# Weights of six projections interleaved by 2, 4 or 8 blocks, and three down projections read downwards

## The chip, the core and the metric

The kernel is one program on one core of a Trainium2 chip. The metric is the device time of one execution in microseconds; the median of the executions timed before the change is 1747.53 us.

## The reference, cut to what matters

The reference runs three layers over 512 tokens of width 1024. Each layer ends in the same kind of feed-forward part: an up projection to twice 2816 channels, a causal convolution of width 3 over the tokens, a gate, and a down projection back to 1024.

```
def conv_ffn(x_n, w_up, conv_w, w_down):
    g, u = jnp.split(causal_dwconv(x_n @ w_up, conv_w), 2, axis=-1)
    return (jax.nn.silu(g) * u) @ w_down
```

The third layer has the same form with a bias behind its convolution. In front of these parts stand a short convolution mixer, a latent attention and a mix of three gating and attention branches; the change doesn't touch those.

## The kernel before, in words

All activations lie transposed, channels on the 128 partitions and the 512 tokens along the free dimension. Every weight matrix is cut on the host into blocks of 128 x 128, and eight blocks that follow each other along the contracted dimension make one tile of 128 partitions x 1024 columns (512 KB). `PHASES` lists the matrices in the order in which they are used; `UP0`, `UP1`, `UP2` have 44 tiles each (one tile per 128 output channels, gate and value alternating), `DN0`, `DN1`, `DN2` have 24 (three per 128 output channels: 22 blocks of 128 contracted channels, filled up to 24). `schedule()` numbers tiles and accumulations through.

A tile's way: SyncE loads it into one of four `raw` buffers, ScalarE rounds it to fp32r into `WH` (L554), VectorE or GpSimd subtract to get the rest `WL` (L990, L509), and TensorE multiplies. There are two `WH` and two `WL` buffers. Activations are split in the same way (`XH`, `XL`; in the down projections `HH`, `HL`), and `dot` multiplies one block as three fp32r matmuls into the same PSUM bank: high by high (L1528), high by low (L1529), low by high (L1530). In each the weight block of 128 columns is the stationary operand (loaded by a weight load of its own in the trace) and 512 tokens are the moving operand. `wide` and `two_tiles` run eight blocks of a tile, `down` runs 22 blocks from three tiles; `up` and `down` loop over the tiles, with the block and the phase known when the program is written. Each `UP` stretch so has 44 x 8 x 3 = 1056 matmuls, each `DN` stretch 8 x 22 x 3 = 528. TensorE takes them in the order written; it waits for tiles and for free banks by semaphores, and VectorE empties a bank after its last matmul.

The kernel reads fp32 data with a step in a few places already: in `window_logits`, `FT[rows, 0, r::4]` and `FT[rows, g, r::4]` are stationary operands with a step of four elements (L1934 and L1939, on 64 partitions; plain fp32, which runs each product as two matmuls with a weight load each), and on L1939 the moving operand has that step as well. `token_squares` (L1573) loads 128 contiguous fp32 columns for a moving operand of one column; L1805 loads 128 contiguous fp32 columns on 64 partitions; L1929 multiplies bf16 with 512 moving columns.

Of the kernel before, what the change touches and what calls it, by code (L numbers as in the profile page):

```python
# [25 lines left out]
P = 128  # L26
D = 1024
KD = D // P
S = 512
# [17 lines left out]
BLK = 8  # L47
TILE = BLK * P
RAW = 4
SPL = 2  # L50
# [22 lines left out]
def const_layout():  # L73
# [10 lines left out]
PHASES = (  # L84
    ("A_CH", 16, [1]), ("A_B", 8, [1]), ("A_OUT", 8, [1]),
    ("UP0", 2 * FF, [1]), ("DN0", 24, [0, 0, 1]),
    ("DKV", 3, [1]), ("DQ", 4, [1]), ("UKV", 4, [4]), ("UQ", 6, [2]), ("WO", 8, [1]),
    ("UP1", 2 * FF, [1]), ("DN1", 24, [0, 0, 1]),
    ("IN2", 8, [0, 0, 0, 4]), ("IN2R", 2, [1]), ("IN2F", 12, [1]), ("OUT2", 8, [1]), ("UP2", 2 * FF, [1]), ("DN2", 24, [0, 0, 1]),
)  # L90

def schedule():

    t0, m0, done_t, done_m, steps = {}, {}, [], [], 0
    for name, tiles, ends in PHASES:
        t0[name], m0[name] = len(done_t), len(done_m)
        for i in range(tiles):
            n = ends[i % len(ends)]  # L100
            for _ in range(n):
                steps += 1
                done_m.append(steps)
            steps += n == 0
            done_t.append(steps)
    return t0, m0, done_t, done_m
# [11 lines left out]
def build(nc, w_tiles, ada_tiles, c_in, x_in, vec_in, const_in, rope_in, mask_in, gsgu_in, wsp_in, pos_in, out):  # L118
    T0, M0, DONE_T, DONE_M = schedule()
# [5 lines left out]
    with ctx:  # L125
        def sb(name, shape, dt=F32, stack=ctx, align=32):
            return stack.enter_context(nc.sbuf_tensor(name, shape, dt, align_bytes=align))
# [19 lines left out]
        WH = [sb(f"WH{i}", [P, TILE], F32R, align=LINE) for i in range(SPL)]  # L147
        WL = [sb(f"WL{i}", [P, TILE], F32R, align=LINE) for i in range(SPL)]
# [225 lines left out]
        def block_a(a):  # L374

            return a // 8 * 2 + a % 2, a % 8 // 2
# [1134 lines left out]
        def _(pe):  # L1511
            mm = nc.tensor.matmul

            def tile_ready(t, i=0, per=0):
                s, n = low_done(t)
                pe.wait_ge(s, i * per + n)
# [6 lines left out]

            def dot(bank, t, blk, xh, xl, first, last):

                h = WH[t % SPL][:, blk * P:(blk + 1) * P]
                lo = WL[t % SPL][:, blk * P:(blk + 1) * P]
                mm(bank, h, xh, start=first, stop=False)  # L1528
                mm(bank, h, xl, start=False, stop=False)  # L1529
                return mm(bank, lo, xh, start=False, stop=last)  # L1530

            def wide(t, M, i=0, per=0, before=None, src=(XH, XL), ready=True, within=None):

                if ready:
                    tile_ready(t, i, per)
                bank_free(M, i, per)
                for k in range(KD):
                    if before:
                        before(k)
                    last = dot(ps[M % 4][:, :], t, k, src[0][:, k, :], src[1][:, k, :], k == 0, k == KD - 1)  # L1540
                    if within is not None and k == 5:
                        sum_squares(within)
                last.then_inc(s_pe, 1)

            def two_tiles(t, M, before):

                tile_ready(t)
                tile_ready(t + 1)
                bank_free(M)
                bank_free(M + 1)  # L1550
                for j, k in ((0, 0), (0, 1), (1, 0), (0, 2), (1, 1), (0, 3), (0, 4), (1, 2), (0, 5), (1, 3), (0, 6),
                             (0, 7), (1, 4), (1, 5), (1, 6), (1, 7)):
                    if j == 0:
                        before(k)
                    last = dot(ps[(M + j) % 4][:, :], t + j, k, XH[:, k, :], XL[:, k, :], k == 0, k == KD - 1)
                    if k == KD - 1:
                        last.then_inc(s_pe, 1)
# [38 lines left out]

            def first_tile():

                def half(w, k):
                    return w[0][:, k * P:(k + 1) * P]  # L1600
                pe.wait_ge(s_hi, 1)
                for k in range(KD + 3):
                    if k < KD:
                        pe.wait_ge(s_xh, k + 1)
                        mm(ps[0][:, :], half(WH, k), XH[:, k, :], start=k == 0, stop=False)
                    if 1 <= k <= KD:
                        pe.wait_ge(s_xl, k)
                        mm(ps[0][:, :], half(WH, k - 1), XL[:, k - 1, :], start=False, stop=False)
                    if k == 3:
                        tile_ready(0)  # L1610
                    if k >= 3:
                        last = mm(ps[0][:, :], half(WL, k - 3), XH[:, k - 3, :], start=False, stop=k == KD + 2)
                last.then_inc(s_pe, 1)

            def low_last(t):

                def half(w, k):
                    return w[t % SPL][:, k * P:(k + 1) * P]
                pe.wait_ge(s_hi, t + 1)
                for k in range(KD):  # L1620
                    mm(ps[t][:, :], half(WH, k), XH[:, k, :], start=k == 0, stop=False)
                    mm(ps[t][:, :], half(WH, k), XL[:, k, :], start=False, stop=False)
                tile_ready(t)
                for k in range(KD):
                    last = mm(ps[t][:, :], half(WL, k), XH[:, k, :], start=False, stop=k == KD - 1)
                last.then_inc(s_pe, 1)

            def a_ch(i):
                start = isinstance(i, int)
                for k in range(4):  # L1630
                    if start and k == 0:
                        first_tile()
                    elif start and k == 1:
                        low_last(1)
                    else:
                        if start and k == 2:
                            pe.wait_ge(s_in["const"], 16)
                        if start:
                            tile_ready(T0["A_CH"] + k)
                        else:  # L1640
                            tile_ready(T0["A_CH"] + 4 + k, i - 1, 4)
                        wide(T0["A_CH"] + k, M0["A_CH"] + k, i, 4, within=N_A if start and k == 2 else None, ready=False)
# [33 lines left out]
            def down(f, phase):  # L1676
                def body(i):
                    for k in range(4):
                        M = M0[phase] + k
                        bank_free(M, i, 4)  # L1680
                        for j in range(3):
                            t = T0[phase] + 3 * k + j
                            if isinstance(i, int):
                                tile_ready(t + 12 * i)
                            else:
                                tile_ready(t + 12, i - 1, 12)
                            n = min(BLK, FF - BLK * j)

                            pe.wait_ge(s_hl, FF * f + BLK * j + n)
                            for b in range(n):  # L1690
                                c = BLK * j + b
                                last = dot(ps[M % 4][:, :], t, b, HH[:, c, :], HL[:, c, :], c == 0, c == FF - 1)
                            last.then_inc(s_pe, 1)
                repeat(pe, KD // 4, body, peel=1)
# [94 lines left out]
            for a in range(BLOCKS_A + 4):  # L1789
                if a == 2:  # L1790
                    pe.wait_ge(s_ev, M0["WO"])
                if a < BLOCKS_A and a % 2 == 0:
                    for c in (a, a + 1):
                        h, qb = block_a(c)
                        L, bank = (qb + 1) * P, ps[SB[c % 4]]
# [6 lines left out]
                    for c in (a, a + 1):  # L1802
                        h, qb = block_a(c)
                        L, half, bank = (qb + 1) * P, h % 2 * HD, ps[SB[c % 4]]
# [16 lines left out]
                if 0 <= b:  # L1821
                    h, qb = block_a(b)
# [373 lines left out]
```

## Time and profile before

| | us |
|---|---|
| executions timed (2) | 1747.57 and 1747.50, median 1747.53 |
| profiled execution, span from first to last instruction | 1748.3 |
| TensorE matmuls busy in it | 1723.8 |
| weight loads busy in it | 1393.1 |
| VectorE busy in it | 1136.2 |

The span of the profiled execution is the only time known of it; it stands 0.8 us above the median of the timed ones. Weight loads are a row of their own in the trace and overlap matmuls. The recorded length of a matmul goes on after the next one has begun, so the pace of a stream of matmuls is read from their starts.

### The profile page before, as it was taken

How to read it: one execution, taken by the hardware profiler on the slowest of the kernel's cores; microseconds unless marked ns; L12 is line 12 of the kernel's file. 1: busy time of each engine (PE TensorE's matmuls, PEld its weight loads, DVE VectorE, ACT ScalarE, POOL GpSimd, SP SyncE). 2: the span in 40 equal slices, each digit the busy share in tenths (PEclk: the TensorE clock that was granted, in tenths of full speed). 3: DMA queues.
4: the chain of work that ended last, by engine and by line, in shares of the span. 5: the costliest groups of instructions: out<-in, count | busy, mean ns of one | idle time of the engine just before them, and what ended most of it. 6: DMA issues, size and time to landing. Idle time of an engine off the chain costs nothing.

```text
span 1748.3 us, 21957 instructions
## 1 busy us (share of the span) xinstructions
PE 1723.8 (99%) x7845; PEld 1393.1 (80%) x7845; DVE 1136.2 (65%) x1428; ACT 679.8 (39%) x919; POOL 393.1 (22%) x169
## 2 busy tenths in 40 slices
PE   9999999999999999999999999999999999999998
PEld 6888788888887876878888888888657788888886
DVE  7566777776656886677777676563765677777222
ACT  4123444444333335444444422432563544444221
POOL 2444100000544330210000055444202200000442
PEclk9999999999999999999999999999999999999999
DMA  5233232233664220132222366332201232222232
GB/s 196 97 108 98 91 99 96 98 96 112 226 216 145 97 85 1 61 108 96 96 96 96 122 218 213 137 107 85 72 1 49 77 103 96 96 96 96 97 109 72
DMA packets 52188, 186.34 MB, mean 107 GB/s; under 512 B 5920, under 2 KB 6048, under 8 KB 52128
## 3 DMA queue, kind: packets, MB, share of 16 engines
q1 hardware_dynamic: 51552, 184.34, 31.6%
q10 hardware_dynamic: 576, 1.20, 0.2%
q8 instruction: 39, 0.64, 0.1%
q14 instruction: 21, 0.17, 0.0%
HBM read 183.41 MB, written 2.10 MB: 106 GB/s over the span
## 4 chain that ended last, share of the span: by engine, by line
PE 91%; DVE 5%; ACT 3%; issue 1%; POOL 0%; DMA 0%; DVEq 0%; ACTq 0%; SPq 0%
PE ps L1528 27%; PE ps L1530 27%; PE ps L1529 27%; PE ps L1828 1%; PE ps L1798 1%; PE ps L1713 1%; PE ps L1715 1%; PE ps L1714 1%; DVE RAB L1105 1%; PE ps L1805 1%; DVE acc L907 1%; PE ps L1817 1%; PE ps L1573 0%; PE ps L1939 0%; PE ps L1587 0%
## 5 line engine op out<-in xcount | busy, mean ns | idle before, releaser
L509 POOL TENSOR_TENSOR WL<-raw,WH 128x1024 fp32r<-128x1024 f32 x156 | 382.0, 2449 | 1320.6 <-ACT WH L554 1320.6
L1528 PE MATMUL ps<-XH,WH 128*128 128x512 f32 x1480 | 579.4, 392 | 1.9 <-POOL XL L516 0.9
L1530 PE MATMUL ps<-XH,WL 128*128 128x512 f32 x1480 | 576.0, 389 | 0.0
L1529 PE MATMUL ps<-XL,WH 128*128 128x512 f32 x1480 | 575.9, 389 | 0.0
L554 ACT ACTIVATE WH<-raw 128x1024 fp32r<-128x1024 f32 x291 | 308.4, 1060 | 571.9 <-PE ps L1530 534.0
L1528 PEld LDWEIGHTS ps<-XH,WH 128*128 128x128 f32 x1480 | 277.9, 188 | 63.8 <-issue 2.5
L1530 PEld LDWEIGHTS ps<-XH,WL 128*128 128x128 f32 x1480 | 277.8, 188 | 58.2
L1529 PEld LDWEIGHTS ps<-XL,WH 128*128 128x128 f32 x1480 | 277.9, 188 | 58.0 <-issue 1.0
L1528 PE MATMUL ps<-HH,WH 128*128 128x512 f32 x528 | 205.5, 389 | 0.0
L1529 PE MATMUL ps<-HL,WH 128*128 128x512 f32 x528 | 205.4, 389 | 0.0
L1530 PE MATMUL ps<-HH,WL 128*128 128x512 f32 x528 | 205.4, 389 | 0.0
L990 DVE TENSOR_TENSOR WL<-raw,WH 128x1024 fp32r<-128x1024 f32 x135 | 165.1, 1223 | 32.9 <-ACT WH L554 32.0
L628 ACT ACTIVATE HH<-CU 128x512 f32 (+1 forms) x66 | 41.8, 633 | 210.7 <-DVE CU L1032 137.1
L1528 PEld LDWEIGHTS ps<-HH,WH 128*128 128x128 f32 x528 | 99.1, 188 | 21.0 <-issue 0.3
L1530 PEld LDWEIGHTS ps<-HH,WL 128*128 128x128 f32 x528 | 99.1, 188 | 20.6
L1529 PEld LDWEIGHTS ps<-HL,WH 128*128 128x128 f32 x528 | 99.1, 188 | 20.6
L907 DVE TENSOR_TENSOR acc<-acc,SQ 128x512 f32<-128x512 f32 x59 | 79.3, 1344 | 19.5 <-ACT SQ L603 17.4
L918 DVE SCALAR_TENSOR_TENSOR XL<-X,vec,XH 128x512 fp32r<-128x512 f32 (+1 forms) x32 | 57.6, 1815 | 32.1 <-ACT XH L601 27.0
L965 DVE SCALAR_TENSOR_TENSOR X<-ps,gm,X 128x512 f32<-128x512 f32 x16 | 12.0, 751 | 96.1 <-PE ps L1530 96.1
L961 DVE TENSOR_TENSOR X<-ps,X 128x512 f32 (+1 forms) x32 | 22.1, 691 | 78.2 <-PE ps L1530 78.2
L1002 DVE TENSOR_TENSOR TU<-ps,rb 128x512 f32<-128x512 f32 x44 | 30.4, 692 | 58.9 <-PE ps L1530 58.9
L639 ACT ACTIVATE CG<-CG 128x512 f32<-128x512 f32 x44 | 27.8, 632 | 99.3 <-DVE CG L1012 99.3
(280 smaller groups left out, 1958.0 us busy)
## 6 DMA issues: line engine op xcount, KB each, us to landing
raw<-w_tiles SPq DMA_DIRECT2D x291, 512.0 KB, 3.3
ada<-ada_tiles SPq DMA_DIRECT2D x32, 512.0 KB, 5.6
trig<-ada_tiles SPq DMA_DIRECT2D x16, 512.0 KB, 6.9
X<-x_in SPq DMA_DIRECT2D x4, 512.0 KB, 6.3
out_x<-X SPq DMA_DIRECT2D x8, 256.0 KB, 2.0
RAB<-c_in SPq DMA_DIRECT2D x2, 512.0 KB, 4.6
MK<-mask_in ACTq DMA_DIRECT2D x1, 640.0 KB, 3.8
trig<-rope_in SPq DMA_DIRECT2D x2, 256.0 KB, 2.9
```

What stands on the lines that cost most here:

```text
L509: nc.gpsimd.tensor_tensor(WL[k % SPL][:, :], raw[:, k, :], f32(WH[k % SPL][:, :]), ALU.subtract).then_inc(s_lo, 1)
L554: nc.scalar.activation(WH[t % SPL][:, :], raw[:, slot, :], ACT.Copy).then_inc(s_hi, 1)
L628: nc.scalar.activation(at(HH, jj), CU[:, :], ACT.Copy).then_inc(s_hh, 1)
L639: nc.scalar.activation(CG[:, :], CG[:, :], ACT.Silu, bias=vcol("conv_b", jj) if bias else 0.0)\
L907: v.tensor_tensor(acc[:, :], acc[:, :], SQ[:, k % 2, :], ALU.add).then_inc(s_acc, 1)
L918: v.scalar_tensor_tensor(dst_l, src, g, f32(dst_h), ALU.mult, ALU.subtract).then_inc(sem_l, 1)
L961: ins = v.tensor_tensor(at(X, m), bank, at(X, m), ALU.add)
L990: v.tensor_tensor(WL[t % SPL][:, :], raw[:, t % RAW, :], f32(WH[t % SPL][:, :]), ALU.subtract).then_inc(s_lov, 1)
L1002: ins = v.tensor_tensor(pad[:, 2:S + 2], ps[M % 4][:, :], rb[:, :], ALU.mult)
L1528: mm(bank, h, xh, start=first, stop=False)
L1529: mm(bank, h, xl, start=False, stop=False)
L1530: return mm(bank, lo, xh, start=False, stop=last)
```

## The change

For each of the six phases `LAID` names a step and a direction. The host writes the blocks of a tile in groups of 2 (`UP0`, `DN0`), 4 (`UP1`, `DN1`) or 8 (`UP2`, `DN2`) with their columns interleaved, so that column c of the blocks of a group lie next to each other; `dot` then takes a block as 128 columns with a step of 2, 4 or 8 elements. In the down phases `dot` also takes the moving operand and the bank with a step of -1, from the last token to the first, so that each token's sum lands where it did. Tiles keep their size, and the numbers multiplied are the same.

```
+LAID = {"UP0": (2, 1), "DN0": (2, -1), "UP1": (4, 1), "DN1": (4, -1), "UP2": (8, 1), "DN2": (8, -1)}
+
+def laid(t0, t):
+    for name, tiles, _ in PHASES:
+        if name in LAID and t0[name] <= t < t0[name] + tiles:
+            return LAID[name]
+    return (1, 1)
...
             def dot(bank, t, blk, xh, xl, first, last):
 
-                h = WH[t % SPL][:, blk * P:(blk + 1) * P]
-                lo = WL[t % SPL][:, blk * P:(blk + 1) * P]
+                step, way = laid(T0, t)
+                at_blk = blk // step * step * P + blk % step
+                cols = slice(at_blk, at_blk + (P - 1) * step + 1, step)
+                h, lo = WH[t % SPL][:, cols], WL[t % SPL][:, cols]
+                bank, xh, xl = bank[:, ::way], xh[:, ::way], xl[:, ::way]
                 mm(bank, h, xh, start=first, stop=False)
                 mm(bank, h, xl, start=False, stop=False)
                 return mm(bank, lo, xh, start=False, stop=last)
...
-    def tiles(w, cols=None):
+    def tiles(phase, w, cols=None):
...
-        t = t.reshape(-1, BLK, P, P).transpose(0, 2, 1, 3)
+        step = LAID.get(phase, (1, 1))[0]
+        t = t.reshape(-1, BLK // step, step, P, P).transpose(0, 3, 1, 4, 2)
         return t.reshape(-1, P, TILE)
```

The same indexing is written into `first_tile` and `low_last`, whose tiles 0 and 1 belong to phase `A_CH` and keep a step of 1.

## Rows read from the trace of the kernel before

**Rows 1.** The page's head and parts 1 and 2: span, TensorE, granted clock

```profile
span 1748.3 us, 21957 instructions
...
PE 1723.8 (99%) x7845; PEld 1393.1 (80%) x7845; DVE 1136.2 (65%) x1428; ACT 679.8 (39%) x919; POOL 393.1 (22%) x169
...
PEclk9999999999999999999999999999999999999999
```

**Rows 2.** The page's part 4, chain that ended last, shares by engine and line

```profile
PE 91%; DVE 5%; ACT 3%; issue 1%; POOL 0%; DMA 0%; DVEq 0%; ACTq 0%; SPq 0%
PE ps L1528 27%; PE ps L1530 27%; PE ps L1529 27%; PE ps L1828 1%; PE ps L1798 1%; PE ps L1713 1%; PE ps L1715 1%; PE ps L1714 1%; DVE RAB L1105 1%; PE ps L1805 1%; DVE acc L907 1%; PE ps L1817 1%; PE ps L1573 0%; PE ps L1939 0%; PE ps L1587 0%
```

**Rows 3.** Stretches UP1, DN1, UP2, DN2: length; PE, PEld, DVE, ACT, POOL busy; clock

```profile
751.40:992.90 241.50, 240.80 (x1059) 198.46 (x1058) 175.99 (x221) 103.15 (x135) 2.39 (x1) 1.00 0.30 99
992.90:1112.70 119.80, 119.80 (x529) 99.06 (x528) 76.85 (x83) 36.05 (x41) 56.99 (x23) 1.00 0.60 206
1375.20:1615.90 240.70, 239.84 (x1056) 198.15 (x1057) 177.75 (x226) 106.38 (x140) 5.16 (x4) 1.00 0.29 94
1615.90:1735.70 119.80, 119.80 (x529) 99.03 (x528) 27.30 (x20) 30.57 (x33) 52.65 (x22) 1.00 0.26 84
```

**Rows 4.** Waits of TensorE, longest total first: us in total, times, longest

```profile
PE ps L1904 <- DVE ZB L1402: 2.6, 5, 0.9
```

**Rows 5.** Timeline inside UP0, start us and length us, matmuls and weight loads

```profile
300.18 0.39 PE L1528 MATMUL ps<-XH,WH 128*128 128x512 f32 x1
300.19 0.19 PEld L1529 LDWEIGHTS ps<-XL,WH 128*128 128x128 f32 x1
...
302.00 0.39 PE L1530 MATMUL ps<-XH,WL 128*128 128x512 f32 x1
302.00 0.19 PEld L1528 LDWEIGHTS ps<-XH,WH 128*128 128x128 f32 x1
```

**Rows 6.** Groups of weight loads by form: busy us, mean ns, idle before

```profile
L1528 PEld LDWEIGHTS ps<-HH,WH 128*128 128x128 f32 x528 | 99.1, 188 | 21.0 <-issue 0.3 <-POOL WL L509 0.2
...
L1805 PEld LDWEIGHTS ps<-KR,QR 64*128 64x128 f32 x64 | 4.8, 184 | 5.1 <-issue 5.1
```

**Rows 7.** Lines L1934 and L1939: durations ns min/median/max of loads with step four

```profile
L1934 PEld LDWEIGHTS ps<-FT x16: 304/328/329, 1293.2 to 1314.1; 64*128 64x128 f32 x16
L1939 PEld LDWEIGHTS ps<-FT x32: 304/328/329, 1293.2 to 1315.0; 64*128 64x128 f32 x32
```

**Rows 8.** Timeline of weight loads with a step of four, in window_logits

```profile
1293.18 0.30 PEld L1939 LDWEIGHTS ps<-FT 64*128 64x128 f32 x1 [0.42 <-issue]
...
1293.39 0.33 PEld L1939 LDWEIGHTS ps<-FT 64*128 64x128 f32 x1
...
1293.62 0.56 PEld L1939 LDWEIGHTS ps<-FT 64*128 64x128 f32 x2
1294.09 0.56 PEld L1934 LDWEIGHTS ps<-FT 64*128 64x128 f32 x2
```

**Rows 9.** Timeline of matmuls there: one alone, then a run of three

```profile
1294.07 0.41 PE L1939 MATMUL ps<-FT 64*128 64x128 f32 x1
...
1294.95 0.88 PE L1939 MATMUL ps<-FT 64*128 64x128 f32 x3
```

**Rows 10.** Timeline of eight contiguous fp32 loads in a row (token_squares)

```profile
1113.50 0.97 PEld L1573 LDWEIGHTS ps<-cst,rbl 128*128 128x128 f32 x8
```

**Rows 11.** Group of the bf16 matmuls with 512 columns, by form

```profile
L1929 PE MATMUL ps<-MK,mask 128*128 128x512 bf16 x12 | 3.3, 382 | 0.8 <-DVE PCT L1464 0.8
```

**Rows 12.** Timeline of three of them in a row

```profile
1292.44 0.81 PE L1929 MATMUL ps<-MK,mask 128*128 128x512 bf16 x3
```

More of the change, by code:

```diff
@@ L1597, in first_tile @@
             def first_tile():
+                step, way = laid(T0, 0)
                 def half(w, k):
-                    return w[0][:, k * P:(k + 1) * P]
+                    at_blk = k // step * step * P + k % step
+                    return w[0][:, at_blk:at_blk + (P - 1) * step + 1:step]
                 pe.wait_ge(s_hi, 1)
@@ L1615, in low_last @@
             def low_last(t):
+                step, way = laid(T0, t)
                 def half(w, k):
-                    return w[t % SPL][:, k * P:(k + 1) * P]
+                    at_blk = k // step * step * P + k % step
+                    return w[t % SPL][:, at_blk:at_blk + (P - 1) * step + 1:step]
                 pe.wait_ge(s_hi, t + 1)
@@ L2167 @@
     w_all = np.ascontiguousarray(np.concatenate([
-        tiles(a["a_w_in"][0], interleave(D, 2 * D, KD)), tiles(a["a_w_in"][0], np.arange(D)),
-        tiles(a["a_w_out"][0]), tiles(a["ffn_w_up"][0], up_cols), tiles(a["ffn_w_down"][0]),
-        tiles(a["w_dkv"], dkv_cols), tiles(a["b_w_dq"][0]), tiles(a["w_ukv"], ukv_w[:, 0].reshape(-1)),
-        rows_first(a["w_ukv"], ukv_w[:, 1].reshape(-1), S), tiles(a["b_w_uq"][0], uq_cols),
-        tiles(a["b_w_o"][0]), tiles(a["ffn_w_up"][1], up_cols), tiles(a["ffn_w_down"][1]),
-        rows_first(a["w_in_2"][0], in2_rows, S), tiles(a["w_in_2"][0], c_v[P:]),
-        tiles(a["w_in_2"][0], in2_cols), tiles(a["w_out_2"][0]), tiles(a["w_up_2"][0], up_cols),
-        tiles(a["w_down_2"][0]),
+        tiles("A_CH", a["a_w_in"][0], interleave(D, 2 * D, KD)), tiles("A_B", a["a_w_in"][0], np.arange(D)),
+        tiles("A_OUT", a["a_w_out"][0]), tiles("UP0", a["ffn_w_up"][0], up_cols), tiles("DN0", a["ffn_w_down"][0]),
+        tiles("DKV", a["w_dkv"], dkv_cols), tiles("DQ", a["b_w_dq"][0]), tiles("UKV", a["w_ukv"], ukv_w[:, 0].reshape(-1)),
+        rows_first(a["w_ukv"], ukv_w[:, 1].reshape(-1), S), tiles("UQ", a["b_w_uq"][0], uq_cols),
+        tiles("WO", a["b_w_o"][0]), tiles("UP1", a["ffn_w_up"][1], up_cols), tiles("DN1", a["ffn_w_down"][1]),
+        rows_first(a["w_in_2"][0], in2_rows, S), tiles("IN2R", a["w_in_2"][0], c_v[P:]),
+        tiles("IN2F", a["w_in_2"][0], in2_cols), tiles("OUT2", a["w_out_2"][0]), tiles("UP2", a["w_up_2"][0], up_cols),
+        tiles("DN2", a["w_down_2"][0]),
     ]))
```

## The prediction

> **What bounds the kernel now.** I read the page's head first: TensorE's matmuls are busy 99% of a span of 1748.3 us, with the granted clock in its top tenth in every slice, so the 2.4 GHz level [rows 1]. The chain of waits says the same thing: 91% of the end is TensorE, and 81% are the three lines of `dot` [rows 2]. Then the stretches by stage: UP1, DN1, UP2 and DN2 are TensorE from end to end (119.80 of 119.80 us in DN1), while VectorE and ScalarE have room in each of them [rows 3]. Nothing else holds TensorE for long: its longest entry in the table of waits is 2.6 us, on another stage [rows 4]. So whatever the change does to the pace of TensorE in the six stretches goes one to one into the time; nothing covers it, and a slower TensorE makes every other engine's work easier to hide.
>
> The pace is the number to get right. DN1 has 528 matmuls in 119.80 us, 226.9 ns each [rows 3]; inside UP0 eight steps from 300.18 to 302.00 give 227.5 ns, as near as a timeline printed to 10 ns can [rows 5]. Each matmul has a weight load of its own. It starts right behind the start of the matmul before (300.19 after 300.18), lasts 188 ns, and about 39 ns pass before the next load (21.0 us of idle over 528) [rows 5, 6]. Loads are therefore hidden today, but their recorded length leaves little room.
>
> **The change part by part.** No instruction is added or removed. Tiles have the same size, so DMAs, the rounding on ScalarE and the subtractions on VectorE and GpSimd, which read and write whole tiles, are untouched, and no wait or queue is changed. VectorE finds the same numbers at the same places of a bank. What changes is how 6 stretches x (1056 or 528) = 4752 matmuls read: all of them load their weights with a step, and the 1584 of the down projections stream downwards.
>
> *Step 4 (UP1, DN1; 1584 loads).* The trace has weight loads of 128 fp32 columns with just this step, in `window_logits`. They last 304 to 329 ns, median 328 [rows 7], against 184 ns for the same shape on 64 partitions without a step [rows 6]. The length is not the price, since loads overlap; the price is how soon the next may start. Without a step, eight loads in a row take 0.97 us, the last of them about 0.19, so one every 111 ns [rows 6, 10]. With a step of four, two loads from 1293.62 to 1294.09 are 235 ns apart, and the three matmuls behind them as well ((0.88 - 0.41) / 2 = 0.235 us) [rows 8, 9]. The moving operand there is only 128 columns long, so I take this for the load's pace. Only the first pair after a pause is nearer, 1293.18 to 1293.39, 210 ns [rows 8]. So the pace of stepped loads is 210 to 235 ns, against 226.9 ns of the matmuls that have to hide them: just inside or just outside. A stream of loads without pauses is what the changed stretches are, so I take 235 ns: every matmul is then paced by the load, 235 - 226.9 = 8.1 ns more. 1584 x 8.1 ns = 12.8 us. Bounds: nothing, if the 210 ns hold, and 328 - 226.9 = 101 ns each, 160 us, if loads didn't overlap at all (every row in a stream speaks against this). A gain is excluded: no stepped load in the trace is shorter than an unstepped one.
>
> *Step 8 (UP2, DN2; 1584 loads).* No row shows it. The nearest is step 4, and I take the same 12.8 us; the bounds are nothing and a second doubling (below).
>
> *Step 2 (UP0, DN0; 1584 loads).* No row shows it either. It lies between the unstepped load (111 ns, hidden) and step 4 (235 ns), so between nothing and 12.8 us. I take nothing: the pace has 116 ns to lose before it shows, and half of the doubling at step 4 would still be hidden.
>
> On this the Trainium skill, "SBUF — State Buffer", section Specifications (TRN2), has a rule: memory lines are 16 bytes long, and full bandwidth needs at least two hits per line. By it fp32 at a step of 2 would cost nothing, and steps of 4 and 8 would cost alike, one hit per line each. The trace agrees at a step of 4 (328 against 184 ns) and shows neither 2 nor 8. By this rule the sum is the one taken here, and it raises the chance that step 2 is free.
>
> *Downwards (DN0, DN1, DN2; 1584 matmuls).* No row has a negative step, neither in a moving operand nor in a bank. Neighbours stay neighbours, so I take nothing. The upper bound comes from the one place where a broken run is seen: a step of four takes a load from 111 to 235 ns, 2.1 times; the same factor on 226.9 ns would be 250 ns more on each of 1584 matmuls, 395 us. The lower bound is nothing.
>
> *Sum:* 1748.3 + 12.8 + 12.8 = 1773.9 us for the profiled execution; it stands 0.8 us above the median, so 1773.1 us, 1.5% over 1747.5. A measurement here tells about 2% from no change.
>
> **The rivals.** *The loads stay hidden.* If the pace of a stepped load beside an fp32r matmul is 210 ns, as in the first pair [rows 8], 17 ns are left and nothing changes: 1747.5 us. For it speaks that the slower pairs belong to plain fp32, with loads that already stand in line, while here each load would have a short pause; against it that loads 17 ns apart are nearly in line. 
>
> *Step 2 costs as well, or the switch comes on top.* If a step of 2 has the pace of 4, then 4752 x 8.1 = 38.5 us: 1786.0 us. Or the stepped load doesn't replace the matmul's pace alone: three bf16 matmuls with as many columns run at (0.81 - 0.38) / 2 = 0.215 us [rows 11, 12], so 12 ns of the 226.9 are not columns; if they are added to the 235 in 3168 matmuls, 20 ns x 3168 = 64 us, 1811 us. What speaks for the first is that nothing in the trace tells a step of 2 from one of 4; against it, the 116 ns of slack.
>
> *A downward stream, or step 8, runs at half rate (slower than before by far).* One mechanism with one place: fp32r feeds a column every 0.44 ns (226.9 / 512) in DN0, DN1 and DN2, and if that rate rests on fetching neighbours together in rising order, a falling order loses it. It decides as soon as 512 columns take more than 235 ns. Price: twice 226.9 is +359 us on 1584 matmuls, 2.1 times +395 us: 2107 to 2168 us, with or without the load's 25.6. If it is the loads with a step of 8 that double once more, to 470 ns, that is 1584 x 243 = 385 us, about 2145 us with step 4's share. Nothing in the trace speaks for either; that no row shows a negative step is what keeps the chance up. The Trainium skill, "PSUM — Partial Sum Buffer", section Specifications (TRN2), warns that a bank's lines are 8 bytes and any pattern that isn't contiguous slows matmuls significantly; whether falling order counts as contiguous it doesn't say, and no run here shows it.
>
> *The reversal isn't one.* Both sides of a product are turned, so a program with both turned back would give the same sums. Then the downward part costs nothing, which is the value taken; the time is the forecast's.
>
> **How the numbers follow.** Loads pace steps 4 and 8 and the rest is free: 0.36, own range 1760 to 1782 (3168 loads at 231 to 238 ns). Hidden throughout: 0.28, 1747 us. Step 2 too, or the switch on top: 0.16, 1786 to 1811. Half rate downwards or at step 8: 0.20 (0.14 and 0.06), above 2100. The predicted time is the first's, 1773 us. The range leaves out the half-rate cases alone: from 1744, 0.2% under the hidden case, to 1815, just over the switch on top. Within 2% (up to 1782) lie the hidden case and nearly all of the first: 0.63. Slower by more: 0.16 + 0.20 = 0.36. Faster: no row gives a way, 0.01.
>
> **What would show it.** In the stretches of UP1, DN1, UP2 and DN2 the starts of matmuls should lie 235 ns apart, with weight loads some 330 ns long and next to no idle time before them; UP0 and DN0 should stay at 227 ns, with loads of 188 ns or somewhat more. UP and DN stretches of one step should have the same pace, if downward reading is free; a DN stretch that is slower than its UP stretch would be the half-rate case, UP2 slower than UP1 the cost of distance, UP0 at 235 ns the cost of any step. The prediction is wrong if the pace of stretches with 4 or 8 stays at 227 ns, or goes beyond 240.

## The result, and the profile after

The changed kernel takes 1801.97 us (two executions, 1801.2 and 1802.75) against 1747.53 us: ratio 1.031, 95% interval 1.028 to 1.034. That is 54.4 us more, 2.1 times the 25.6 us that the prediction's sum gave, and inside its range.

The page's head and the chain that ended last, of the changed kernel, answer to [rows 1, 2]:

```profile
span 1801.0 us, 21957 instructions
...
PE 1775.2 (99%) x7845; PEld 1568.5 (87%) x7845; DVE 1131.9 (63%) x1428; ACT 683.7 (38%) x919; POOL 390.5 (22%) x169
...
PEclk9999999999999999999999999999999999999999
...
PE 91%; DVE 5%; ACT 3%; issue 1%; POOL 0%; DMA 0%; DVEq 0%; ACTq 0%; SPq 0%
```

TensorE bounds the kernel as before, at the same clock; what grew is its own work, and the weight loads, busy 1568.5 us instead of 1393.1. The six stretches of the changed kernel, UP0, DN0, UP1, DN1, UP2, DN2 in that order (columns as in [rows 3]):

```profile
184.40:432.50 248.10, 247.52 (x1059) 203.96 (x1058) 175.82 (x221) 104.13 (x135) 2.40 (x1) 1.00 0.29 95
432.60:556.50 123.90, 123.38 (x529) 103.86 (x528) 69.69 (x75) 36.56 (x41) 56.52 (x23) 1.00 0.59 204
762.20:1012.20 250.00, 249.44 (x1060) 248.68 (x1059) 176.02 (x221) 104.21 (x135) 2.40 (x1) 1.00 0.29 96
1012.30:1135.40 123.10, 123.10 (x529) 123.10 (x529) 76.80 (x83) 35.98 (x41) 54.94 (x23) 1.00 0.58 201
1396.00:1656.90 260.90, 260.11 (x1055) 259.10 (x1056) 176.99 (x226) 108.68 (x140) 5.15 (x4) 0.99 0.26 87
1657.20:1788.30 131.10, 131.10 (x529) 131.10 (x529) 27.18 (x20) 30.60 (x33) 52.13 (x22) 1.00 0.23 77
```

UP1, DN1, UP2 and DN2 had 241.50, 119.80, 240.70 and 119.80 us before [rows 3]; UP0 and DN0, in the same view:

```profile
184.50:426.00 241.50, 240.80 (x1060) 198.41 (x1059) 175.80 (x221) 103.65 (x135) 2.40 (x1) 1.00 0.30 97
426.00:545.70 119.70, 119.70 (x529) 99.08 (x528) 73.16 (x75) 36.60 (x41) 56.72 (x23) 1.00 0.61 211
```

So the six grew by 6.6, 4.2, 8.5, 3.3, 20.2 and 11.3 us, 54.1 together, which is the loss. (The two profiled spans differ by 52.7 us, 1801.0 - 1748.3, so the rest of the kernel was 1.4 us shorter in that execution; the argument doesn't need it.) The reader should see the busy time of the weight loads (203.96 in the first row): with steps of 4 and 8 they are busy from end to end (248.68 of 250.00 us, 123.10 of 123.10), where before they left 17% of DN1 free; with a step of 2 they leave as much free as ever (203.96 of 248.10), and the stretch is longer all the same. The two readings don't have the same cause.

For the pace I use 100 us out of the middle of each stretch. The number behind the matmuls' busy time counts those that touch the window, some 1.7 more than fit into it; 100 us divided by that number less 1.7 is the distance from one matmul to the next. The changed kernel, same order:

```profile
250.00:350.00 100.00, 100.00 (x430) 82.73 (x429) 70.00 (x90) 40.90 (x54) 0.00 (x0) 1.00 0.29 94
...
850.00:950.00 100.00, 100.00 (x427) 100.00 (x427) 69.75 (x89) 40.19 (x54) 0.00 (x0) 1.00 0.29 94
1022.00:1122.00 100.00, 100.00 (x431) 100.00 (x429) 62.08 (x62) 28.69 (x34) 46.62 (x21) 1.00 0.62 217
1480.00:1580.00 100.00, 100.00 (x410) 100.00 (x410) 67.46 (x85) 39.52 (x51) 0.00 (x0) 1.00 0.27 90
1670.00:1770.00 100.00, 100.00 (x404) 100.00 (x403) 19.20 (x12) 22.63 (x25) 43.78 (x19) 1.00 0.27 92
```

The kernel before has 443 in such a window in UP1 and DN1, 226.7 ns:

```profile
850.00:950.00 100.00, 100.00 (x443) 82.84 (x442) 71.41 (x92) 42.09 (x56) 0.00 (x0) 1.00 0.29 99
1003.00:1103.00 100.00, 100.00 (x443) 82.64 (x442) 65.44 (x64) 29.27 (x34) 49.88 (x21) 1.00 0.65 223
```

From the starts of all matmuls in the trace, waits over 260 ns left out, the paces of the changed kernel are:

| | step | UP | DN (downwards) |
|---|---|---|---|
| layer 1 | 2 | 233.3 ns | 233.3 ns |
| layer 2 | 4 | 235.0 ns | 233.4 ns |
| layer 3 | 8 | 244.7 ns | 248.5 ns |

A timeline inside UP0 answers to [rows 5]: six steps in 1.40 us, with loads still 0.19 us long.

```profile
300.33 0.39 PE L1542 MATMUL ps<-XH,WH 128*128 128x512 f32 x1
300.33 0.19 PEld L1543 LDWEIGHTS ps<-XL,WH 128*128 128x128 f32 x1
...
301.73 0.39 PE L1542 MATMUL ps<-XH,WH 128*128 128x512 f32 x1
```

### The profile page after: what moved, and what is told of

It is laid out like the page before. It is cut to its first block, busy times and chain, and to the rows that moved or that the text cites. A ratio compares the mean times of both kernels' runs of the same rounds, so it can differ in the third digit from the quotient of the medians.

```text
span 1801.0 us, 21957 instructions
## 1 busy us (share of the span) xinstructions
PE 1775.2 (99%) x7845; PEld 1568.5 (87%) x7845; DVE 1131.9 (63%) x1428; ACT 683.7 (38%) x919; POOL 390.5 (22%) x169
## 4 chain that ended last, share of the span: by engine, by line
PE 91%; DVE 5%; ACT 3%; issue 1%; POOL 0%; DMA 0%; DVEq 0%; ACTq 0%; SPq 0%
PE ps L1542 27%; PE ps L1543 27%; PE ps L1544 27%; PE ps L1848 1%; PE ps L1818 1%; PE ps L1733 1%; PE ps L1735 1%; PE ps L1734 1%; DVE RAB L1116 1%; PE ps L1825 1%; DVE acc L918 1%; PE ps L1837 1%; PE ps L1587 0%; PE ps L1959 0%; PE ps L1926 0%
## 5 line engine op out<-in xcount | busy, mean ns | idle before, releaser
L1542 PE MATMUL ps<-XH,WH 128*128 128x512 f32 x1480 | 590.9, 399 | 2.7 <-DVE XL L1313 1.0
L1543 PE MATMUL ps<-XL,WH 128*128 128x512 f32 x1480 | 588.4, 398 | 0.0
L1544 PE MATMUL ps<-XH,WL 128*128 128x512 f32 x1480 | 587.4, 397 | 0.0
L1542 PEld LDWEIGHTS ps<-XH,WH 128*128 128x128 f32 x1480 | 372.1, 251 | 37.7 <-issue 3.5
L1543 PEld LDWEIGHTS ps<-XL,WH 128*128 128x128 f32 x1480 | 372.7, 252 | 31.4 <-issue 0.7
L1544 PEld LDWEIGHTS ps<-XH,WL 128*128 128x128 f32 x1480 | 373.1, 252 | 30.8
L1543 PE MATMUL ps<-HL,WH 128*128 128x512 f32 x528 | 212.3, 402 | 0.0
L1542 PEld LDWEIGHTS ps<-HH,WH 128*128 128x128 f32 x528 | 148.7, 282 | 7.2 <-issue 0.9
L1544 PEld LDWEIGHTS ps<-HH,WL 128*128 128x128 f32 x528 | 149.0, 282 | 6.4
L1543 PEld LDWEIGHTS ps<-HL,WH 128*128 128x128 f32 x528 | 148.9, 282 | 6.4
```

## The experiments

Paces below are read in the same way. All kernels of this section change what `dot` reads in the six stretches alone, but for the halved matmuls, which are halved wherever `dot` is used. The first four start from the changed kernel. All the others start from the kernel before, with its plain tiles, so they multiply other numbers and serve for their times alone.

**Direction taken back.** The change with every direction set to 1.

```
-LAID = {"UP0": (2, 1), "DN0": (2, -1), "UP1": (4, 1), "DN1": (4, -1), "UP2": (8, 1), "DN2": (8, -1)}
+LAID = {"UP0": (2, 1), "DN0": (2, 1), "UP1": (4, 1), "DN1": (4, 1), "UP2": (8, 1), "DN2": (8, 1)}
```

> The change with its steps of 2, 4 and 8, and every operand read upwards. Theory 1 (direction is free, the step alone costs): the down stretches keep their pace within 3 ns of the changed kernel's 233, 233 and 248 ns per matmul, and the time is 1800 to 1803 us. Rival (part of the down stretches' loss is the falling order): their pace falls back, at a step of 2 to 227 ns, 3.4 us less in that stretch, and the time lies 3 to 15 us under the changed kernel's 1802.

1800.77 us, ratio 1.0303 (1.0285 to 1.0322): the steps alone carry the loss. DN0 keeps 233.3 ns, DN1 goes from 233.4 to 235.0, DN2 from 248.5 to 244.1. The first and the last window are DN1 and DN2:

```profile
1022.00:1122.00 100.00, 100.00 (x427) 100.00 (x427) 62.51 (x61) 28.68 (x34) 46.33 (x21) 1.00 0.63 216
1480.00:1580.00 100.00, 100.00 (x412) 100.00 (x410) 67.49 (x85) 39.59 (x51) 0.00 (x0) 1.00 0.28 91
1670.00:1770.00 100.00, 100.00 (x412) 100.00 (x411) 19.45 (x13) 22.31 (x25) 45.62 (x19) 1.00 0.28 91
```

(The middle row is UP2, where nothing changed.) The time is theory 1's, and so are the paces at 2 and 4; at 8 DN2 moved by 4.4 ns, more than the 3 that it allowed. The next run shows that the price of a falling order was only hidden here.

**Direction alone.** No steps; downwards in DN0, DN1 and UP2.

```
+LAID = {"UP0": (1, 1), "DN0": (1, -1), "UP1": (1, 1), "DN1": (1, -1), "UP2": (1, -1), "DN2": (1, 1)}
```

> No interleaving: all steps 1; the moving operand and the bank are read downwards in the down projections of layers 1 and 2 and in the up projection of layer 3, upwards elsewhere. Theory 1 (direction is free): 226.8 ns per matmul in all six stretches, 1747 to 1749 us. Rival (a falling order costs the 6.5 ns that the down stretch with a step of 2 lost): 233 ns in the three stretches that read downwards, 2112 x 6.5 ns = 14 us more, 1761 us.

1762.22 us, ratio 1.0074 (1.0057 to 1.009), 13 us more. The three downward stretches have 233.3 ns, the three upward ones 226.7. UP1, DN1 and UP2:

```profile
850.00:950.00 100.00, 100.00 (x443) 82.81 (x442) 72.88 (x94) 42.53 (x56) 0.00 (x0) 1.00 0.28 94
1003.00:1103.00 100.00, 100.00 (x430) 80.58 (x429) 61.78 (x61) 28.38 (x33) 47.14 (x20) 1.00 0.63 216
1480.00:1580.00 100.00, 100.00 (x430) 80.56 (x429) 70.52 (x90) 41.77 (x54) 0.00 (x0) 1.00 0.29 94
```

So theory 1 is out: a falling order costs 6.6 ns per matmul by itself, and a step of 2 costs 6.6 ns by itself, but both together in DN0 cost 6.6, not 13. These are not prices that add up.

**Steps and directions at other places.**

```
+LAID = {"UP0": (4, -1), "DN0": (4, 1), "UP1": (8, -1), "DN1": (8, 1), "UP2": (2, -1), "DN2": (2, 1)}
```

> Same parts at other places: up and down of layer 1 with a step of 4, of layer 2 with 8, of layer 3 with 2; here the up projections read downwards and the down projections upwards. If the step sets the pace: 233 to 235 ns in layer 1, 245 to 248 in layer 2, 233 in layer 3, and a time of 1801 to 1803 us as for the changed kernel. If the place does (the third layer's stretches are slower whatever the step): 245 to 248 ns stay in layer 3. If the direction decides between the 235.2 and 233.4 ns that up and down had at a step of 4, and between 245 and 248 at 8, these two values change places.

1803.97 us, ratio 1.0314 (1.0293 to 1.0334). 233.4 and 235.0 ns in layer 1, 248.3 and 244.7 in layer 2, 233.3 in both of layer 3. The pace goes with the step and not with the layer; at a step of 4 downwards is 1.6 ns faster, at 8 some 4 ns slower, in up and in down stretches alike. Layer 2 (step 8), up downwards and down upwards:

```profile
850.00:950.00 100.00, 100.00 (x404) 100.00 (x404) 66.14 (x85) 38.72 (x51) 0.00 (x0) 1.00 0.27 89
1022.00:1122.00 100.00, 100.00 (x410) 99.87 (x409) 47.17 (x62) 27.93 (x33) 45.39 (x17) 1.00 0.56 196
```

**Matmuls of half the length**, so that a slow load shows its own pace.

```
-                mm(bank, h, xh, start=first, stop=False)
...
+                for w, x, begin, end in ((h, xh, first, False), (h, xl, False, False), (lo, xh, False, last)):
+                    for a in (0, S // 2):
+                        ins = mm(bank[:, a:a + S // 2], w, x[:, a:a + S // 2], start=begin and a == 0,
+                                 stop=end and a > 0, skip_group_check=True)
```

> The change, every operand upwards, and each matmul of dot split in two of 256 columns, each with a weight load of its own (9504 instead of 4752 in the six stretches; twice the loads everywhere). 256 columns take about half of 226.8 ns, so a load that needs longer shows its own pace. Theory A (a stepped load is the slower party): the pace of a step of 2 stays at 233 ns or close to it, that of 4 at 233 to 235, of 8 at 245 to 248, however short the matmul. Theory B (the load is hidden and stepping adds something to each matmul beside it): a step of 2 gives about 113 + 7 = 120 to 127 ns, and only 4 and 8 are held by their loads, at 210 ns or more.

Matmuls of 256 columns follow each other after 120.0 ns with no step (in `A_CH` and other stretches) and after 120.0 ns with a step of 2; after 233.3 ns with a step of 4 and 241 ns with 8. Windows in a stretch in front of UP0 (no step), in UP0, UP1 and UP2:

```profile
30.00:130.00 100.00, 100.00 (x835) 100.00 (x834) 59.72 (x61) 20.55 (x21) 43.71 (x18) 1.00 0.29 95
...
220.00:320.00 100.00, 100.00 (x836) 100.00 (x835) 69.35 (x88) 40.72 (x53) 0.00 (x0) 1.00 0.27 90
...
820.00:920.00 100.00, 100.00 (x430) 100.00 (x430) 35.30 (x45) 21.70 (x28) 0.00 (x0) 1.00 0.14 48
...
1850.00:1950.00 100.00, 100.00 (x417) 100.00 (x417) 34.53 (x44) 20.48 (x26) 0.00 (x0) 1.00 0.13 42
```

For steps of 4 and 8 theory A holds: the load is the slower party also beside a matmul of half the length, though at 8 its pace is 241 ns here and 244.2 beside 512 columns. For 2 it falls: its load fits into 120 ns and can't hold up a matmul of 227. But theory B's 7 ns aren't there either: at 256 columns the step of 2 costs nothing, at 512 it costs 6.6. (With 256 columns the loads are busy all the time without a step as well, so whether load or matmul sets the 120.0 ns isn't told apart.)

**Which side of the product falls.** Helpers choose the columns of the block, of the bank and of the moving operand apart. Each entry of `ARMS` has them in that order; `block`, `up` and `down` stand for a plain block, rising and falling order. `every(n)` lets the eight blocks of a tile start at floats 0 to 7.

```
+def every(step):
+    return lambda w, blk: w[:, blk:blk + (P - 1) * step + 1:step]
...
+ARMS = {
+    "UP0": (block, up, down), "DN0": (block, down, up),
+    "UP1": (every(4), up, down), "DN1": (every(8), down, up),
+    "UP2": (every(8), up, down), "DN2": (block, half, second),
+}
...
+                h, lo = cut(WH[t % SPL], blk), cut(WL[t % SPL], blk)
+                bank, xh, xl = bank_cut(bank), x_cut(xh), x_cut(xl)
```

> The kernel before with six different forms of dot, one in each stretch; weights aren't interleaved and the two sides of a product aren't turned together, so its products are other numbers. Up 1: only the moving operand downwards. Down 1: only the bank downwards. Up 2: step 4 and moving downwards. Down 2: step 8 and bank downwards. Up 3: step 8 and moving downwards. Down 3: 256 moving columns with a step of 2. Theory M (the 6.7 ns of a falling order are the memory reads of the moving operand): 233 ns in up 1 and 227 in down 1; 233 in up 2 (as with both sides turned), 244 in down 2 (as upwards), 248 in up 3. Theory P (they are the writes to the bank): 227 in up 1, 233 in down 1, 235 in up 2, 248 in down 2, 245 in up 3. Down 3 has 120 ns if a step of 2 reads as fast as none, near 227 if each column then takes a read of its own.

233.3, 226.8, 233.4, 244.2, 248.3 and 226.7 ns. Theory M holds in all five stretches that test it: what a falling order changes is the read of the moving operand; a bank written downwards costs nothing. In the sixth, 256 columns read with a step of 2 take as long as 512 without one. Moving operand downwards, bank downwards, and 256 columns with a step of 2:

```profile
250.00:350.00 100.00, 100.00 (x431) 80.55 (x430) 69.99 (x90) 40.73 (x53) 0.00 (x0) 1.00 0.29 94
440.00:540.00 100.00, 100.00 (x442) 82.59 (x442) 60.34 (x62) 30.40 (x35) 50.47 (x21) 1.00 0.65 225
...
1670.00:1770.00 100.00, 100.00 (x443) 91.18 (x442) 22.02 (x14) 24.79 (x27) 50.57 (x21) 1.00 0.28 95
```

**Other lengths.** Fewer tokens, so work is left out.

```
+ARMS = {
+    "UP0": (every(2), first(384), first(384)), "DN0": (block, last(384), last(384)),
+    "UP1": (block, first(384), first(384)), "DN1": (block, last(256), last(256)),
+    "UP2": (every(2), first(448), first(448)), "DN2": (every(2), last(256), last(256)),
+}
```

> The kernel before with six forms of dot that leave out the last of the 512 tokens, so its products are incomplete. Up 1: step 2, 384 columns. Down 1: no step, downwards, 384. Up 2: no step, 384. Down 2: no step, downwards, 256. Up 3: step 2, 448. Down 3: step 2, downwards, 256. Unstepped upward matmuls took 226.7 ns at 512 and 120.0 at 256 columns, so 173.3 at 384 and 200 at 448. Theory H (one more hand-over of 6.7 ns for each matmul whose load or stream isn't plain): 180 in up 1 and down 1, 173.3 in up 2, 126.7 in down 2, 206.7 in up 3, 126.7 in down 3. Theory C (the load's reads meet those of the moving stream at certain places of memory, which depends on how the two run beside each other): the extra is not the same at every length; 0 at 256 as in the run with half columns, and something between 0 and 6.7 ns at 384 and 448.

Half a miss: with shorter matmuls TensorE waits for its tiles (85 distances of 260 ns and more in UP0 alone), so these are only the distances between neighbours that weren't waited for. 384 columns: 174.1 ns plain, 175.3 with a step of 2, 179.3 downwards. 448 columns with a step of 2: 204.2 ns where 200 was worked out. At 256 columns, 134 and 127 ns with the waits' remainder in them tell nothing. What can be read is that the extra of a step of 2 grows with the length: 0 at 256 (halved matmuls), 1 at 384, 4 at 448 (against the 200, which is an estimate), 6.6 at 512. A fixed hand-over (theory H) doesn't do that.

**Other steps.**

```
+ARMS = {
+    "UP0": (every(3), up, up), "DN0": (every(5), up, up),
+    "UP1": (every(6), up, up), "DN1": (every(7), up, up),
+    "UP2": (every(3), down, down), "DN2": (twos, up, up),
+}
```

> The kernel before with weight blocks read at other steps without an interleaved layout, so its products are other numbers. Up 1: step 3. Down 1: 5. Up 2: 6. Down 2: 7. Up 3: step 3 and both sides downwards. Down 3: step 2 from the start of a plain block. Theory L (a load pays for each line of four floats, half a line for nothing): step 3, with 1.33 columns a line, is slower than 2 and not slower than 4: 233 to 235 ns; steps 5, 6 and 7, a line each, as 4: 233 to 235 in down 1, up 2 and down 2, and 8 alone is slower at 245. Rival (the price grows with the distance that a load covers): 235, 237, 239 and 242 for 4, 5, 6 and 7 up to 245 for 8. Down 3: 233 if the step costs, 227 if the places did.

Steps 3, 5, 6, 7: 234.7, 237.9, 236.8, 238.6 ns; 3 downwards 233.3; 2 from plain starts 233.3. Step 3 came as theory L has it, 5 to 7 lie between 4 and 8 as the rival has it, though 6 is below 5. The starts of `every(n)` are mixed into these paces; `twos` starts where plain blocks do, so its 233.3 ns belong to the step. Windows of steps 3 and 6:

```profile
250.00:350.00 100.00, 100.00 (x428) 100.00 (x427) 69.44 (x88) 40.29 (x53) 0.00 (x0) 1.00 0.29 94
...
850.00:950.00 100.00, 100.00 (x424) 100.00 (x424) 69.00 (x89) 39.88 (x52) 0.00 (x0) 1.00 0.29 94
```

**No step, another place.** Plain blocks of 128 columns that start some floats later.

```
+def off(n):
+    return lambda w, blk: w[:, blk % 7 * P + n:blk % 7 * P + n + P]
...
+ARMS = {
+    "UP0": (off(1), up, up), "DN0": (off(4), up, up),
+    "UP1": (off(16), up, up), "DN1": (off(64), up, up),
+    "UP2": (block, short(2), from_(2)), "DN2": (block, short(16), from_(16)),
+}
```

> The kernel before, no steps, everything upwards; weight blocks start 1, 4, 16 or 64 floats later (up 1, down 1, up 2, down 2), so its products are other numbers; in up 3 the stream starts 2 floats later and has 510 columns, in down 3 16 floats later and 496. Theory H (a hand-over for patterns that aren't plain): 226.7 ns in the first four, 225.8 in up 3, 220 in down 3, since all of them are plain. Theory C (places of load and stream in memory decide): some of the first four have 6.7 ns more, or some ns less, than 226.7, and up 3 or down 3 differ from 225.8 and 220 by as much.

232.4, 233.3, 233.3 and 226.7 ns; 234.6 ns for 510 columns from float 2, 226.7 for 496 from float 16. This is the run that decides between theories H and C. Sixteen floats later, with no step and no falling order, a plain load costs the same 6.6 ns; sixty-four floats later it costs nothing. Shifting the stream instead of the load costs as much (226.7 in place of 220, an estimate: 226.7 less 16 columns at the rate between 256 and 512). UP1 and DN1:

```profile
850.00:950.00 100.00, 100.00 (x431) 80.12 (x430) 70.11 (x90) 41.48 (x54) 0.00 (x0) 1.00 0.29 94
1022.00:1122.00 100.00, 100.00 (x443) 82.65 (x442) 65.46 (x64) 29.28 (x34) 50.18 (x21) 1.00 0.63 217
```

**More places.**

```
+ARMS = {
+    "UP0": (off(8), up, up), "DN0": (off(2), up, up),
+    "UP1": (off(32), up, up), "DN1": (off(48), up, up),
+    "UP2": (off(60), up, up), "DN2": (off(56), up, up),
+}
```

> The kernel before, no steps, everything upwards; weight blocks start 8, 2, 32, 48, 60 and 56 floats later (up 1, down 1, up 2, down 2, up 3, down 3), so its products are other numbers. A load that starts 4, 16 and 64 floats later took 232 to 234, 233.3 and 226.9 ns per matmul in earlier runs, with the right places 226.7. Theory C (places in memory, repeating every 64 floats): 231 to 234 ns for all that are nearer than half of 64 floats, that is 8, 2, 60, 56 and 48; 32 floats at 226.7 or 233.3. If some place gives less than 226.7 ns, the kernel before has its operands at a place that can be improved on. Rival (any start that isn't that of a block of 512 bytes costs): 233 in all six, which the 64 floats above already speak against.

233.3, 230.7, 232.4, 228.9, 226.8 and 233.3 ns. The expectation that all but 32 would cost was wrong for 60, which is as good as 0, and partly for 48. The stretch of 60:

```profile
1480.00:1580.00 100.00, 100.00 (x443) 82.80 (x442) 73.56 (x94) 41.30 (x54) 0.00 (x0) 1.00 0.30 97
```

**A step of 2 at other places.**

```
+def twos(n):
+    return lambda w, blk: w[:, blk % 6 * P + n:blk % 6 * P + n + 2 * P - 1:2]
+ARMS = {
+    "UP0": (twos(16), up, up), "DN0": (twos(8), up, up),
+    "UP1": (twos(32), up, up), "DN1": (twos(48), up, up),
+    "UP2": (twos(64), up, up), "DN2": (twos(96), up, up),
+}
```

> The kernel before with weight blocks read at a step of 2, no interleaved layout, starting 16, 8, 32, 48, 64 and 96 floats after a plain block (up 1, down 1, up 2, down 2, up 3, down 3), so its products are other numbers. Theory C (a step of 2 loses 6.7 ns since its reads meet those of the stream, not for the step itself): the pace depends on the start, and one or more of the six fall from 233.3 to 226.7 ns. Theory H (the step itself costs): 233.3 in all six.

230.0, 232.1, 231.4, 233.3, 233.3 and 231.4 ns. The pace depends on the start, which theory H excludes, but no start brings it back to 226.7, so the stronger half of the expectation failed.

**A moving operand that stands still.** One column read 512 (or 128) times.

```
+def still(n):
+    return lambda ap: ap[:, 0:1].to_broadcast([P, n])
+ARMS = {
+    "UP0": (every(2), up, still(S)), "DN0": (every(8), up, still(S)),
+    "UP1": (every(4), first(P), still(P)), "DN1": (every(8), first(P), still(P)),
+    "UP2": (every(4), first(P), first(P)), "DN2": (every(8), first(P), first(P)),
+}
```

> The kernel before with loads at a step and a moving operand that stays on one column (step 0), so that no stream runs through memory beside the load; products are other numbers, and in up 2, down 2, up 3 and down 3 only 128 columns are multiplied. Up 1: step 2, 512 still columns. Down 1: step 8, 512 still. Up 2: step 4, 128 still. Down 2: step 8, 128 still. Up 3: step 4, 128 columns of a stream. Down 3: step 8, 128 columns of a stream. Theory C (collisions with the stream are what a step of 2, and the excess of 8 over 4, cost): 226.7 ns or less in up 1, one value between 210 and 227 in down 1, up 2 and down 2, and 233 and 241 in up 3 and down 3. Theory L (the load alone is slower at a step of 8): 241 in down 1, down 2 and down 3, 210 to 233 in up 2.

With a step of 2 and 512 still columns: 215.8 ns, less than the pace of the kernel before, as theory C has it. Step 8 with 512: 237.8, where theory C had 227 at most; the load with a step of 8 is slower by itself, as theory L has it, if not by as much. In the four stretches with 128 columns the granted clock fell to 0.50 (1.2 GHz), so they are no measure at the full clock; the step of 4 had 233.1 ns there too, and 8 had 238 to 240. UP0, DN0, UP1:

```profile
250.00:350.00 100.00, 100.00 (x465) 90.37 (x464) 76.97 (x98) 43.90 (x59) 0.00 (x0) 1.00 0.31 100
425.00:525.00 100.00, 100.00 (x422) 100.00 (x422) 53.07 (x60) 27.44 (x31) 48.94 (x20) 1.00 0.60 210
850.00:950.00 100.00, 100.00 (x430) 100.00 (x430) 70.49 (x90) 41.19 (x54) 0.00 (x0) 0.50 0.29 94
```

**Every step beside a still operand**, 512 columns throughout.

```
+ARMS = {
+    "UP0": (block, up, still), "DN0": (every(4), up, still),
+    "UP1": (every(8), up, still), "DN1": (every(2), up, still),
+    "UP2": (every(4), up, still), "DN2": (every(3), up, still),
+}
```

> The kernel before with 512 still columns (step 0) as moving operand in the six stretches, so that nothing streams through memory beside a load; products are other numbers. Loads: no step in up 1, 4 in down 1, 8 in up 2, 2 in down 2, 4 in up 3, 3 in down 3. Theory C (what a load beside a stream costs is the meeting of their reads, and the kernel before pays it too): 215.8 ns in up 1, as step 2 had with still columns, 11 ns under the 226.7 of before; 215.8 in down 2 and down 3; the load's own pace where it is the slower party, 233.3 in down 1 and up 3, 238 in up 2. Rival (11 ns are the price of an fp32r matmul with plain loads, and step 2 merely hid it): 226.7 in up 1.

No step 215.8 ns, 2 215.9, 3 216.3, 4 233.3 (both stretches), 8 237.8, all at the full clock, as theory C has it. UP0 (no step), DN0 (4) and UP1 (8):

```profile
250.00:350.00 100.00, 100.00 (x465) 87.58 (x464) 76.95 (x98) 43.71 (x59) 0.00 (x0) 1.00 0.30 100
425.00:525.00 100.00, 100.00 (x430) 100.00 (x430) 59.57 (x62) 29.42 (x34) 46.19 (x21) 1.00 0.63 218
850.00:950.00 100.00, 100.00 (x422) 100.00 (x422) 69.71 (x89) 39.83 (x53) 0.00 (x0) 1.00 0.28 92
```

So the kernel before pays for its stream too: 226.7 - 215.8 = 10.9 ns per matmul, at the best place found. That these are lost to the load isn't shown, since no run has a stream without a load beside it; that the 4 to 6.6 ns on top of them are, is shown, since they come and go with the load's place and are gone beside a still operand.

**Is there a better place?**

```
+ARMS = {
+    "UP0": (off(62), up, up), "DN0": (off(63), up, up),
+    "UP1": (off(52), up, up), "DN1": (off(44), up, up),
+    "UP2": (off(40), up, up), "DN2": (off(58), up, up),
+}
```

> The kernel before, no steps, everything upwards; weight blocks start 62, 63, 52, 44, 40 and 58 floats later (up 1, down 1, up 2, down 2, up 3, down 3), so its products are other numbers. So far 226.7 ns at 0, 60 and 64 floats, 229 at 48, 231 to 235 at 1 to 32 and 56. Theory C leaves open whether some place is better than the one that the kernel before has: one of the six under 226 ns would say so, and a kernel with its weights there would be faster than both; if all have 226.7 or more, the kernel before already stands at the best place found.

233.3, 230.0, 231.9, 230.0, 233.3 and 231.1 ns: none. Of 17 starts of the load tried, 0, 60 and 64 are best, with 226.7. No version that beats the kernel before came out of this.

These are means. In UP2 of this run (40 floats) distances of 231, 238 and 231 ns repeat: 231 from a matmul that streams `XH` beside a load from `WH`, 238 from one that streams `XL` beside a load from `WL`. So with one and the same start, the buffers that load and stream read count as well:

```profile
1500.10 0.40 PE L1557 MATMUL ps<-XL,WH 128*128 128x512 f32 x1
1500.10 0.19 PEld L1558 LDWEIGHTS ps<-XH,WL 128*128 128x128 f32 x1
1500.34 0.39 PE L1558 MATMUL ps<-XH,WL 128*128 128x512 f32 x1
1500.34 0.19 PEld L1556 LDWEIGHTS ps<-XH,WH 128*128 128x128 f32 x1
1500.57 0.39 PE L1556 MATMUL ps<-XH,WH 128*128 128x512 f32 x1
```

## Why the prediction was off

**What bounds the kernel** was right: TensorE is busy through all six stretches, nothing covered the loss, and 54.1 us of longer stretches made 54.4 us of time. Two terms of the sum failed, step 8 by its size and step 2 by its reasoning. That the time still lies inside the range is luck: its upper end was set by the rival of the switch on top, which didn't take place.

**Step 4, the load sets the pace** was right in cause and size. Loads became busy all the time, and the pace taken from `window_logits`, 235 ns, came out at 235.0 and 233.4; 11.8 us (8.5 + 3.3) against 12.8. The run with every step beside a still operand shows the 233.3 to be the load's own. The rival in which loads stay hidden is out; its 210 ns belonged to a first load after a pause.

**Step 8, "I take the same 12.8 us"**, is the term that was mis-sized most: 31.5 us (20.2 + 11.3, some 1.5 of it single waits in UP2). The load sets the pace here too, but beyond the 240 ns that the prediction named as its sign of being wrong. Two things were missing. The load's own pace is slower than at 4, 237.8 against 233.3 ns, 7 us on 1584 matmuls; and beside a stream it loses a further 6 to 11 ns (244.1 to 248.5), which at 4 is at most 1.7. No second doubling took place.

**Step 2, "I take nothing: the pace has 116 ns to lose before it shows"**, failed in its reasoning: 10.8 us (6.6 + 4.2, some 0.8 of it single waits in DN0 that the run without the falling order didn't have). The slack was there. Loads stay at 0.19 us, and 120 ns are enough for them. But whether a load is ready in time isn't the only thing that it can cost: beside a streaming operand a load slows the matmul, by an amount that depends on where the two stand in memory. Two things show this: a plain block 16 floats further costs 6.6 ns and one 64 floats further nothing, and with the stream standing still steps of 1, 2 and 3 all have 215.8 to 216.3 ns. At a step of 2 the loss was 3.3 to 6.6 ns at every start tried. The prediction's rival "step 2 costs as well" came true in its time (1786 to 1811 us), not for its reason. Its other half, 12 ns that come on top of the load's 235, is out: UP1 and DN1 have 235.0 and 233.4. That some 12 of the 226.9 ns aren't columns was well read: 10.9 of them go when the stream stands still.

**Downwards, "I take nothing"**, was nearly right in the sum (1802.0 us, and 1800.8 without it), by luck, and wrong in itself. Alone it costs 6.6 ns (13 us in the run of direction alone, over 2112 matmuls); beside a step of 2 it costs nothing more, beside 4 it gains 1.6 ns, beside 8 it loses 4. It is the read that does it, not the bank. The half-rate rivals are out, at 8 and downwards, and so is the reversal that isn't one, since the order shows in the pace.

Missing 18.7 us at step 8 and 10.8 at step 2, less 1.0 at step 4, make the 28.5 us between the sum and the stretches.

**On the pages.** The Trainium skill, "SBUF — State Buffer", section Specifications (TRN2), wants two hits on a line of 16 bytes for full bandwidth. For the load the runs agree at 2 (it keeps up with matmuls of 120.0 ns), while 4 and 8 differ by 4.5 ns (233.3 and 237.8 beside a still operand) where it has them alike. The Trainium skill, "TensorE: Matmul & The Clock Gate", section Step-by-step: what each phase is for, says that loading the next weights doesn't steal read bandwidth from the running matmul, since there are two ports; here the same stream takes 226.7 to 233.3 ns depending on the place of a plain load beside it, which says otherwise for fp32r.

**What stays open.** That load and stream lose time to each other by place is shown; how they meet in the memory is not, no run moved both together, and the best starts found (0, 60, 64 floats) follow no rule that I can give. Why two causes of 6.6 ns don't add up, why they grow with the length of the matmul, and why a load with a step of 8 is slower by itself, stays open as well. No stream was tried beside no load, upward or downward, so how much of the 10.9 ns in the kernel before, and of the 6.6 ns of a falling order, is the stream's own isn't known.

## What to carry to other kernels

A transfer or load that is hidden by its duration can still slow what hides it: before calling an operand's new layout free, ask what it reads beside, and measure the pace of the pair, not the length of the load. Keep stationary blocks and moving operands of fp32r matmuls at the places that were measured as good (here blocks at multiples of 64 floats and streams at their tile's start); a shift of four floats cost 3% of the pace. Weight steps of 4 to 8 made the load the bound of a matmul of 512 columns here; to tell such a bound from a collision, halve the matmul or let its moving operand stand still.

## What I had not expected of the hardware

- An fp32r matmul of 512 columns takes 215.8 ns beside a plain load when its moving operand stands still, and 226.7 ns in the kernel before; 10.9 ns of each matmul there come with the stream.
- A shift of plain weights by 1 to 32 floats (six shifts tried) costs 4 to 6.6 ns per matmul, and by 60 or 64 none.
- The pace of loads with a step of 4 is 233 ns at the full and at half the granted clock alike.
- A moving operand of 256 columns with a step of 2 took 226.7 ns, as long as 512 without one; 256 without one took 120.0.
- A bank written from its last column to its first takes 226.8 ns, as upwards.
